# First modulation and Q/K projection in quarters of the channels; two fold units to TensorE; the first head turned inside the projection

**Profiler page.** The page is one execution under the profiler, slowest core; times in us unless marked ns, Lnnn a source line. Parts: engine busy times, 40 slices in busy tenths (PEclk is TensorE's granted clock), DMA queues, the critical chain, the costliest instruction groups (busy, mean ns, idle before and its releaser), DMA issues.

```text
span 1406.3 us, 17000 instructions
## 1 busy us (share of the span) xinstructions
PE 1349.5 (96%) x6717; PEld 1125.1 (80%) x6717; DVE 1134.7 (81%) x1031; ACT 811.2 (58%) x812; POOL 243.1 (17%) x338
## 2 busy tenths in 40 slices
PE   4999989999999999989999999999999999999995
PEld 3787557799999986788888888888888888888884
DVE  2697866567687656658999999999999999999997
ACT  4432764423232223355777777777777777777772
POOL 4000580000000013001999200000000000000101
PEclk9999999999999999989999999999999999999998
DMA  9967344854554437537899999999999999999991
GB/s 313 382 224 268 131 147 160 307 200 159 180 179 155 175 135 246 207 135 288 278 409 385 369 412 372 375 395 351 415 375 372 412 357 391 392 354 410 369 414 57
DMA packets 119239, 409.75 MB, mean 291 GB/s; under 512 B 8386, under 2 KB 31091, under 8 KB 102259
## 3 DMA queue, kind: packets, MB, share of 16 engines
q1 hardware_dynamic: 111376, 382.24, 71.8%
q0 software_dynamic: 6704, 23.14, 5.4%
q10 hardware_dynamic: 1074, 3.23, 0.6%
HBM read 398.58 MB, written 9.99 MB: 291 GB/s over the span
## 4 chain that ended last, share of the span: by engine, by line
PE 89%; POOL 4%; DVE 3%; DMA 1%; ACT 1%; issue 1%; SPq 0%; POOLq 0%; DVEq 0%; ACTq 0%
PE ps L1814 27%; PE ps L1816 27%; PE ps L1815 27%; PE ps L2195 1%; POOL xn L724 1%; DMA raw<-in_ada_w 1%; POOL o_rstd L722 1%; PE ps L1884 1%; PE ps L2096 1%; DVE ring_lo L1611 1%; POOL o_msq L720 1%; PE ps L2038 1%; PE ps L1860 1%; DMA gbc<-in_cache_v 1%; PE ps L1825 1%
## 5 line engine op out<-in xcount | busy, mean ns | idle before, releaser
L1611 DVE TENSOR_TENSOR ring_lo<-raw,ring_hi 128x2048 fp32r<-128x2048 f32 (+1 forms) x210 | 450.5, 2167 | 35.1 <-ACT ring_hi L1047 34.8
L1047 ACT ACTIVATE ring_hi<-raw 128x2048 fp32r<-128x2048 f32 (+1 forms) x210 | 381.3, 1820 | 122.4 <-PE ps L1816 116.8
L1814 PE MATMUL ps<-ring_hi,xe 128*128 128x512 f32 x536 | 212.1, 396 | 2.0 <-DVE xe L1671 1.1
L1816 PE MATMUL ps<-ring_lo,xe 128*128 128x512 f32 x536 | 209.7, 391 | 0.0
L1815 PE MATMUL ps<-ring_hi,xe 128*128 128x512 f32 x536 | 209.6, 391 | 0.0
L823 ACT ACTIVATE ring_hi<-raw 128x2048 fp32r<-128x2048 f32 x52 | 99.2, 1913 | 165.5 <-PE ps L1816 155.9
L1191 DVE TENSOR_TENSOR ring_lo<-raw,ring_hi 128x2048 fp32r<-128x2048 f32 x52 | 118.2, 2288 | 80.9 <-ACT ring_hi L823 80.7
L1611 DVE TENSOR_TENSOR ring_lo_more<-raw,ring_hi_more 128x2048 fp32r<-128x2048 f32 (+1 forms) x70 | 151.6, 2166 | 12.6 <-ACT ring_hi_more L1047 12.6
L1047 ACT ACTIVATE ring_hi_more<-raw 128x2048 fp32r<-128x2048 f32 (+1 forms) x70 | 127.4, 1820 | 39.1 <-PE ps L1816 37.8
L1814 PEld LDWEIGHTS ps<-ring_hi,xe 128*128 128x128 f32 x536 | 101.2, 189 | 22.5 <-DVE xe L1671 1.6
L1816 PEld LDWEIGHTS ps<-ring_lo,xe 128*128 128x128 f32 x536 | 101.1, 189 | 21.2
(11 more groups left out here) (325 smaller groups left out, 2447.9 us busy)
## 6 DMA issues: line engine op xcount, KB each, us to landing
raw<-in_w_gu_e SPq DMA_DIRECT2D x128, 1024.0 KB, 8.9
raw<-in_w_down_e SPq DMA_DIRECT2D x88, 1024.0 KB, 9.3
raw<-in_w_gu_e SPq DMA_DIRECT2D x64, 768.0 KB, 7.2
raw<-in_ada_w SPq DMA_DIRECT2D x40, 1024.0 KB, 5.7
raw<-in_w_gu SPq DMA_DIRECT2D x44, 512.0 KB, 4.8
raw<-in_w_qkv SPq DMA_DIRECT2D x12, 1024.0 KB, 9.9
raw<-in_w_down SPq DMA_DIRECT2D x11, 1024.0 KB, 5.1
raw<-in_ada_w SPq DMA_DIRECT2D x16, 512.0 KB, 13.3
```

Source lines behind the costliest of these rows:

```text
L1047: act.activation(ehi[m % RINGM][:, 0:w], raw[:, (MOE_U0 + m) % RAW, 0:w], ACT.Copy).then_inc(hi_ready, 1)
L1611: dve.tensor_tensor(elo[m % RINGM][:, 0:w], raw[:, (MOE_U0 + m) % RAW, 0:w], ehi[m % RINGM][:, 0:w].bitcast(F32), ALU.subtract).then_inc(l ...
L1814: pe.matmul(out, l_hi, r_hi, start=first, stop=False)
L1816: return pe.matmul(out, l_hi, r_lo, start=False, stop=last)
```

**Starting point.**

| | us |
|---|---|
| time, median of 3 (lowest to highest) | 1411.51 (1411.1 to 1412.07) |
| profiled execution, its own time | 1408.14 |
| span of its trace | 1406.3 |
| TensorE busy in the span | 1349.5 (96%) |
| VectorE busy | 1134.7 (81%) |
| ScalarE busy | 811.2 (58%) |
| GpSimd busy | 243.1 (17%) |
| share of TensorE in the chain of waits that ended last | 89% |

**Reference program.**

```python
# m = silu(cond) @ ada_w + ada_b, in six groups of 1024: s1, sc1, g1, s2, sc2, g2
s1, sc1, g1, s2, sc2, g2 = adaln(cond, ada_w_0, ada_b_0, x.dtype)
h = modulate(rmsnorm(x, norm1_g_0), s1, sc1)       # h * (1 + scale) + shift
q, k, v = jnp.split(h @ w_qkv, 3, axis=-1)         # 1024 -> 3 * 1024
q, k = apply_axial_rope(q), apply_axial_rope(k)    # sample tokens only
o = diff_attend(q, k_all, v_all, lam0)             # 8 heads; sample tokens also read a cached K/V
x = x + g1 * diff_out(o, subln_g_0, w_o_0, LAMBDA_INIT_0)
# then: SwiGLU with s2, sc2, g2; layer 1: Fourier mixing, top-2-of-8 expert SwiGLU; final norm
```

**Modification.**

- The first modulation comes in four quarters of the channels (256 each, two units `quart` of 1 MB, pieces of 256 columns). The first 8 units of the projection, which were four (Q, half of the channels) units and four for K, become: four units `qk`, each of two channel blocks by the 1024 outputs of Q (`project_quarter`), then the eight units for K and V as before. While quarter q is projected, TensorE runs the modulation units of quarter q+1.
- x is loaded in three tiles, the first of them ahead of all weights; squares, scaling and turning go tile by tile, and the third tile is turned inside quarter 0. The lambda vectors are loaded and reduced later.
- Of the eight units of group 1 the last two are not folded: TensorE runs them (`ada_unit`) in the last unit but one, and `fold_unit(1)` comes behind them, at the end of the last unit but one.
- Head 0 is turned within the last unit of the projection, behind its first tile (into `ps[2]` and `ps[6]`, then to `fold0`), and its first scores come behind the second tile. `turn_heads(1)` and the first `ada_unit` of group 2 come ahead of `scores(2)`.
- The other edits follow from the new counts of semaphores, or move `rows_of_waves` behind the first row maximum.

```diff
 
-QKV_UNITS = [("qkv", n, kh) for kh in range(2) for n in range(2)] + [("qkv", n, kh) for n in range(2, 6) for kh in range(2)]
+QKV_UNITS = [("qk", q, 0) for q in range(4)] + [("qkv", n, kh) for n in range(2, 6) for kh in range(2)]
 ITEMS = HEADS * TILES
 
 FOLDED = (1, 4)
 BY_PE = tuple(g for g in range(1, 6) if g not in FOLDED)
-FOLD_QKV = {1: (0,), 2: (1,), 3: (2,), 5: (3,), 7: (4, 5), 9: (6, 7)}
-ROPE_AT = {3: 0, 4: 1, 6: 2, 8: 3}
-FIRST = 8
+FOLD_QKV = {2: (0,), 3: (1,), 7: (2, 3), 9: (4, 5)}
+FOLD_TO = {1: 6, 4: KC}
+FOLD_BASE = {1: 0, 4: 6}
+ROPE_AT = {4: 0, 5: 1, 6: 2, 8: 3}
+FIRST = 8 + KC - FOLD_TO[1]
 
...
 
-    s = [("half", 0, 0), ("half", 0, 1), ("half", 0, 2), ("half", 0, 3), QKV_UNITS[0],
-         ("half", 1, 0), ("half", 1, 1), QKV_UNITS[1], ("half", 1, 2), ("half", 1, 3)]
+    s = []
     for i, u in enumerate(QKV_UNITS):
-        if i >= 2:
-            s.append(u)
+        if u[0] == "qk":
+            s += [("quart", u[1], 0), ("quart", u[1], 1)]
+        s.append(u)
         s += [("ada", 1, k) for k in FOLD_QKV.get(i - 2, ())]
...
@@ -108,8 +111,8 @@
 
 
 STREAM = stream_before_experts()
-SPLIT_AT = [u for u, it in enumerate(STREAM) if it[0] not in ("ada", "half")]
-HALF_AT = [u for u, it in enumerate(STREAM) if it[0] == "half"]
+SPLIT_AT = [u for u, it in enumerate(STREAM) if it[0] not in ("ada", "quart")]
+QUART_AT = [u for u, it in enumerate(STREAM) if it[0] == "quart"]
 ADA_AT = [u for u, it in enumerate(STREAM) if it[0] == "ada"]
 QKV0, WO0 = 0, len(QKV_UNITS)
...
@@ -468,12 +477,14 @@
         def slot_free(eng, before):
 
             kind, g, k = STREAM[before]
-            if kind == "ada" and g in FOLDED:
-                eng.wait_ge(folded, KC * FOLDED.index(g) + k + 1)
+            if kind == "ada" and g in FOLDED and k < FOLD_TO[g]:
+                eng.wait_ge(folded, FOLD_BASE[g] + k + 1)
+            elif kind == "ada" and g in FOLDED:
+                eng.wait_ge(ada_used, FIRST - KC + k + 1)
             elif kind == "ada":
                 eng.wait_ge(ada_used, FIRST + KC * BY_PE.index(g) + k + 1)
-            elif kind == "half":
-                eng.wait_ge(ada_used, 4 * g + k + 1)
+            elif kind == "quart":
+                eng.wait_ge(ada_used, 2 * g + k + 1)
             else:
                 eng.wait_ge(lo_ready, SPLIT_AT.index(before) + 1)
...
@@ -496,11 +507,11 @@
         def _(sp):
             def load(slot, kind, a, b, source=None, loaded=raw_loaded):
                 dst = slot_view(slot, kind)
-                if kind == "half":
+                if kind == "quart":
                     for v in range(2):
-                        at = v * D + a * HALF
+                        at = v * D + a * 256
                         sp.dma_start(dst[:, :, v, :],
-                                     ada_rows[0][:, 2 * b:2 * b + 2, at:at + HALF]).then_inc(loaded[slot], 16)
+                                     ada_rows[0][:, 4 * b:4 * b + 4, at:at + 256]).then_inc(loaded[slot], 16)
                     return
                 if kind == "ada":
...
@@ -524,13 +537,15 @@
 
             for r, src in enumerate((t["c_ctx"], t["c"].rearrange("b n -> (b n)"))):
                 sp.dma_start(cvecs[8 * r:8 * r + 8, :], src.rearrange("(k p) -> k p", p=P)).then_inc(cvecs_loaded, 16)
+            x_rows = [t["x_prompt"].rearrange("b p n -> (b p) n")] + [
+                t["x_sample"].rearrange("b (t p) n -> t (b p) n", p=P)[k] for k in range(2)]
+            sp.dma_start(x[:, 0, :], x_rows[0]).then_inc(x_loaded[0], 16)
             for u, (kind, a, b) in enumerate(STREAM):
                 if u >= RAW:
                     slot_free(sp, u - RAW)
                 load(u % RAW, kind, a, b, (t["w_gu_0"], t["w_down_0"]))
-                if u == 0:
-                    sp.dma_start(x[:, 0, :], t["x_prompt"].rearrange("b p n -> (b p) n")).then_inc(x_loaded, 16)
-                    sp.dma_start(x[:, 1:3, :], t["x_sample"].rearrange("b (t p) n -> (b p) t n", p=P)).then_inc(x_loaded, 16)
+                if u in (1, 2):
+                    sp.dma_start(x[:, u, :], x_rows[u]).then_inc(x_loaded[u], 16)
             for m in range(NM):
                 slot = (MOE_U0 + m) % RAW
...
-                act.wait_ge(xT_ps, 2 * k + 1)
-                act.activation(h32[:, 4:8, k * P:(k + 1) * P], ps[:, k, :].rearrange("p (q n) -> p q n", q=4),
-                               ACT.Copy).then_inc(xb_sb, 1)
+
+            def first_square(k):
+                act.wait_ge(x_loaded[k], 16)
+                act.activation(xn[:, k, :], x[:, k, :], ACT.Square, accum_out=ssq[:, 0, k:k + 1]).then_inc(ssq_ready, 1)
+
+            def first_scaled(k):
+                act.wait_ge(rstd_ready, k + 1)
+                act.activation(xn[:, k, :], x[:, k, :], ACT.Copy, scale=rstd[:, 0, k:k + 1]).then_inc(xn_ready, 1)
+
+            def keep_turned(k):
+
+                for half in range(2):
+                    act.wait_ge(xT_ps, 2 * k + half + 1)
+                    ins = act.activation(h32[:, 4 * half:4 * half + 4, k * P:(k + 1) * P],
+                                         ps[:, k + 3 * half, :].rearrange("p (q n) -> p q n", q=4), ACT.Copy)
+                ins.then_inc(xb_sb, 1)
+
             def first_split_hi(half):
 
                 u = SPLIT_AT[QKV0]
@@ -889,48 +909,73 @@
                 act.activation(ring_hi[:, QKV0, cols], raw[:, u % RAW, cols],
                                ACT.Copy).then_inc(hi_ready, 1)
 
+            def first_high(q, k):
+                act.wait_ge(h32_ready, 3 * q + k + 1)
+                act.wait_ge(h32_upper, 3 * q + k + 1)
+                part = (slice(None), slice(2 * q, 2 * q + 2), slice(k * P, (k + 1) * P))
+                act.activation(h_hi[part], h32[part], ACT.Copy).then_inc(hhi_ready, 1)
+
+            def first_modulate(q, k):
+
+                act.wait_ge(mod_a_ready, q + 1)
+                act.wait_ge(xb_sb, k + 1)
+                kc, cols = 2 * q + 1, slice(k * P, (k + 1) * P)
+                act.activation(h32[:, kc, cols], h32[:, kc, cols], ACT.Identity,
+                               scale=mod_a[:, 0, kc, COND[k]:COND[k] + 1],
+                               bias=modv[:, 0, 0, kc, COND[k]:COND[k] + 1]).then_inc(h32_upper, 1)
+                first_high(q, k)
+
+            def lambda_exp():
+                act.wait_ge(lam_sum, 2)
+                act.activation(lams[:, 2:4], lams[:, 0:2], ACT.Exp).then_inc(cond_tanh_lam_exp, 1)
+
+            first_square(0)
+            first_scaled(0)
+            keep_turned(0)
+            first_square(1)
+            first_scaled(1)
             first_split_hi(0)
-
-            def first_high(hf, k):
-                act.wait_ge(h32_ready, 3 * hf + k + 1)
-                act.wait_ge(h32_upper, 3 * hf + k + 1)
-                part = (slice(None), slice(4 * hf, 4 * hf + 4), slice(k * P, (k + 1) * P))
-                act.activation(h_hi[part], h32[part], ACT.Copy).then_inc(hhi_ready, 1)
-
-            def first_modulate(hf):
-
-                act.wait_ge(mod_a_ready, hf + 1)
-                act.wait_ge(xT_ps, 6)
-                act.wait_ge(xb_sb, TILES)
+            first_modulate(0, 0)
+            first_split_hi(1)
+            first_square(2)
+            for k in (1, 2):
+                keep_turned(k)
+                first_modulate(0, k)
+            for q in range(1, MODS):
+                split_hi(QKV0 + q)
                 for k in range(TILES):
-                    cols = slice(k * P, (k + 1) * P)
-                    for q in (4 * hf + 2, 4 * hf + 3):
-                        ins = act.activation(h32[:, q, cols], h32[:, q, cols] if hf else ps[:, 3 + q, cols], ACT.Identity,
-                                             scale=mod_a[:, 0, q, COND[k]:COND[k] + 1],
-                                             bias=modv[:, 0, 0, q, COND[k]:COND[k] + 1])
-                    ins.then_inc(h32_upper, 1)
-                    first_high(hf, k)
-                    if (hf, k) == (0, 0):
-                        first_split_hi(1)
-                    if (hf, k) == (1, 0):
-                        split_hi(QKV0 + 2)
-
-            first_modulate(0)
-            split_hi(QKV0 + 1)
-            first_modulate(1)
-            for s in range(len(QKV_UNITS) + 1):
-                if s and s + 2 <= len(QKV_UNITS):
+                    first_modulate(q, k)
+                if q == 2:
+                    lambda_exp()
+
+            def keep_projected(n, k):
+                if n < 2:
+                    act.wait_ge(qkv_acc, 2 * k + n + 1) if k < 2 else act.wait_ge(unit_used, MODS)
+                elif k < 2:
+                    act.wait_ge(qkv_acc, 2 * n + k + 1)
+                else:
+                    act.wait_ge(unit_used, 2 * n + 2)
+                act.activation((qbuf, kbuf, v)[n // 2][:, k, (n % 2) * HALF:(n % 2 + 1) * HALF],
+                               ps[:, (n % 2) * 3 + k, :], ACT.Copy).then_inc(qkv_sb, 1)
+
+            def head_turned():
+                act.wait_ge(qkT_ps, 1)
```

(323 more changed lines are left out.)

97 lines of the change are left out of this document (42 added, 55 removed).

**Predicted.** TensorE was taken to bound the projection, 99.9% busy from 30 to 130 us. An earlier start gaining 10 us less 8.4 of extra work left about 1.7, carried to the end: 1409.8 us, range 1405 to 1414.5.

**Effect.** Change in run time: +0.33%.

| | before | changed |
|---|---|---|
| time, median (lowest to highest), us | 1411.35 (1410.22 to 1413.93), 10 runs | 1415.38 (1411.91 to 1420.23), 10 runs |
| ratio to before, 95% interval | | 1.0033 (1.0023 to 1.0043) |
| profiled execution, its own time | 1408.14 | 1419.11 |
| span of its trace | 1406.3 | 1417.3 |
| TensorE busy in the span | 1349.5 | 1359.1 |

The changed kernel is slower by 4.0 us, 0.33%, just outside the range that was given. The two traces lie 11.0 us apart: the profiled execution of before is 3.2 us quicker than its median, that of the changed kernel 3.7 us slower. Traces are therefore used here to see what happens at a place, and the timed runs to say what it costs.

The account below looks back on a forecast made before the run.

Parts of the forecast that it names:

- The first projection matmul at 20 us, 10 us gained.: At the start: with quarters about 4.2 MB suffice, landed by 16 us; first matmul at 20 us instead of 30.03.
- 8.4 us of extra TensorE time before the end of the fold's matmuls.: Before the fold's end: quarter units 3.5, x tile's turn 1.5, two group 1 units 1.9, modulation hole 1.5 us.
- The cache lands 8.4 us after the fold, as before; the waiting is moved and nothing is gained or lost.: At head 0: cache lands 8.4 us after the fold; TensorE stalls about 5 us, moving idle time without gain.
- The two tiles behind the wait would cover the head's turning and softmax.: At the projection's end: after the roughly 5 us stall, two tiles cover head 0's turning and softmax.
- VectorE has two folds fewer and so has room.: During the projection: VectorE, 87% busy there, has two folds fewer.
- The strongest other side, 1414.5 us by slow short matmuls and holes.: At the quartered start: short matmuls cost 0.12 us each, modulations leave 4 us of holes; total 1414.5 us; no separate chance.

**Why the prediction was wrong.**

Forecast were 1409.8 us, a small gain; measured were 1415.38 us, 0.33% slower. The main cause of the slowdown is that the cached keys and values land later. Moving two of the eight units of group 1 (the second group of the modulation) from VectorE's fold to TensorE sets free several weight buffers just as the group is finished. Four weight loads of 1 MB are then issued within 2.2 us, right ahead of the 1 MB of cache, on which the first head of attention (head 0) depends. (With the two units left on VectorE the loads came 4.5 to 4.7 us apart.) The cached values landed 7.6 us after issue before the change, and 11.6 and 9.4 us after issue in two executions of the changed kernel. With nothing changed but those loads held back until the cache had landed, the values landed after 4.5 us, and the changed kernel took 1408.04 us instead of 1414.65 on the same chip. Holding the same loads back gave the kernel before 4.1 us. The difference, 2.5 us, is most of the 3.0 us by which the changed kernel was slower in that comparison. Its size is loose: by the spread of the runs it lies between 0.3 and 4.7 us (an estimate), and in the kernel before only 1.3 of the 4.1 us were found at head 0. All the rest of the change (quarters, two units on TensorE, head 0 inside) is worth nothing that can be measured, with room for some 2 us either way: with the loads held the ratios to the kernel before are 0.9981 (0.9970 to 0.9993) with the change and 0.9974 (0.9965 to 0.9983) without.

Point by point:

- *The first projection matmul at 20 us, 10 us gained.* Right: 20.16 us instead of 30.03, and 20.0 to 20.9 in the five other traces with the quartered start.
- *8.4 us of extra TensorE time before the end of the fold's matmuls.* Right in sum. From the first projection matmul to the fold's end TensorE took 107.07 us instead of 101.05, with one tile of 2.72 us fewer in front: 8.7 us more. The parts differ. The six quarter units cost 5.6 us in all (1.88 us for two), 1.6 us more than the four half units, where 3.5 were taken, because a matmul of 128 columns cost half of one of 256 (0.06 us against 0.125). The holes around the modulations were larger in this execution: TensorE idled 2.4 us from 30 to 50 us, where 1.5 were taken (1.1 us when the changed kernel was profiled again). So of the 10 us of the earlier start 1.2 were left at the fold, near the 1.6 that were forecast.
- *The cache lands 8.4 us after the fold, as before; the waiting is moved and nothing is gained or lost.* This is the step that failed. It took an interval measured in one trace as a constant of the transfer. After the change it was 12.45 us, and 10.2 when the changed kernel was run again; with the weight loads beside it held back it was 5.4. The change moved those loads, and the forecast had no term for them. A stall of about 5 us had been forecast ahead of head 0; TensorE stood for 9.2 us (7.0 in the second trace), with two tiles of work behind the wait that it could have done.
- *The clock behind the stall.* It was not in the sum. After the long wait the next matmuls ran at half clock (0.43 us instead of 0.23; granted 0.65 and 0.83 in the windows from 130 to 150 us). From the head's turn to the second scores the trace took 8.7 us at a granted clock of 0.80; with the loads held the same work took 7.1 us at 1.00. By what "TensorE: Matmul & The Clock Gate" (What's actually happening) of the Trainium skill says, the clock has just two levels and falls when the array has been idle; the rows agree, with matmuls of 0.43 and of 0.23 us.
- *The two tiles behind the wait would cover the head's turning and softmax.* True but worth nothing: with the loads held, head 0 inside or behind the projection gave 1408.04 and 1408.51 us.
- *VectorE has two folds fewer and so has room.* Right, and more weighty than the prediction made it. With all eight folds on VectorE and head 0 behind the projection the quartered start took 1415.14 us (1.0026), TensorE stood for 4.84 us at the fold, and the fold ended 3.9 us later than before. The earlier start needed that room to show at the fold at all.
- *The strongest other side, 1414.5 us by slow short matmuls and holes.* The time was near, but the short matmuls were not the reason: 0.06 us each, not 0.12. The case was also added up wrong. At 0.12 us six units cost 7.5 us more than before, not 3.5, and with 4 us of holes instead of 1.5 the sum is 14.9 us against 10 gained, which is 1416.4 us. The upper end of the range, 1414.5, rested on that sum. A range up to 1416.4 would have held the measured time, but by luck, for neither of its terms came true.

The two profiled executions lie 11.0 us apart, the medians 4.0. Of the 11.0 some 4.4 us were lost behind the first head, where the changed kernel's trace shows more time at half clock (3.57 us against 2.61, and 3.63 against 1.97, for the same groups of matmuls); when it was profiled again these two groups took 1.92 and 1.97 us.

**What to carry to other kernels.**

A load that a stage waits for is priced with all the loads that are issued around it, and a change that frees buffers in a bunch issues loads in a bunch. Before a transfer's time is carried over from a trace, list what the change puts beside it. Where prefetches have time and one small transfer has none, let the prefetch queue wait for it: one such wait gave 4.1 us to the kernel before and 6.6 us to the changed one, while the reordering of the whole start gave nothing that could be measured. And an earlier start is worth only what the fullest engine behind it lets through.

**What the runs showed of the hardware.**

- Two transfers of 512 KB from GpSimd's queue landed (the later one, from issue) after 4.5, 4.4 and 5.6 us with the other queue held, 7.6 and 8.4 us with loads spread beside them, and 9.4, 11.6 and 12.1 us behind four loads of 1 MB from SyncE's queue. The 5.6 us are from the kernel before, where a store of 512 KB follows 0.5 us behind on the same queue, and not 3.1 us; whether that is the reason was not tested. "DMA: Bandwidth & Descriptors" (Queues, rings and completion order) of the Trainium skill says that each DMA engine goes round between the queues that have work for it. The changed kernel's trace agrees for a part of the time: from 132 to 134 us each queue moved 68 packets, 0.55 MB of weights and 0.28 MB of the other queue, whose packets are half as long. From 128 to 132 us it was 26 packets of GpSimd's queue against 221.
- The pieces of the first modulation's weights shrank from 2 KB to 1 KB rows. All transfers together moved 341 GB/s in the first 60 us in both kernels, and 359 GB/s against 380 before from 30 to 50 us.
- Which stretches behind an idle gap run at half clock differs between executions of one kernel. In the changed kernel a group of 16 matmuls took 3.57 us in one trace (at 549 us) and 1.92 in another (at 544), each behind the same wait of 2.9 us and eight transposes. A later group of 16 took 3.63 and 1.97 us, each behind a wait of 1.6 us.
